# The opening of a hybrid decoder block, put into the planner's list

## The chip, the cores and the metric

The kernel runs on one core of one Trainium2 chip. The metric is the device time of one execution in microseconds (us); lower is better. The core has five instruction streams that run side by side and wait for each other by semaphores: PE (TensorE, the matmuls; weight loads are shown as PEld), DVE (VectorE), ACT (ScalarE), POOL (GpSimd) and SP (SyncE, which only issues DMAs here). An engine takes its instructions strictly in the order written. PE writes into PSUM, eight banks of 128 x 512 float32.

## What is computed

One layer of a decoder block on 256 tokens plus 16 meta tokens (272 rows), 1024 channels, float32:

```python
u = rmsnorm(h, norm_mix_w); p = u @ w_in
p_pool, p_qkv, p_z, p_a, p_b, g_pool, g_dn = split(p)
A = multiscale_pool_branch(p_pool, ...)          # causal windows 2/4/8/16, then a 256x256 product per group
B = gated_deltanet_branch(p_qkv, p_z, p_a, p_b)  # 8 heads x 128, chunked, one triangular solve per chunk
h = h + (sigmoid(g_pool) * A + sigmoid(g_dn) * B) @ w_out
h = h + hierarchical_moe(rmsnorm(h, norm_ffn_w)) # 4 groups x 8 experts of 1024x512, top 1 group, top 2 experts
out = rmsnorm(h, norm_final_w)[:, 16:]
```

From p_a and p_b, 8 columns each, come the decay `g = -exp(a_log) * softplus(p_a + dt_bias)`, its running sum per chunk, and `beta = sigmoid(p_b)`. All heads need them.

## The kernel before, in words

**Stages.** An opening brings x in, normalizes it and turns it into u (channels on partitions, tokens along the row). The mixer then projects u with W_in, 56 tiles of 128 columns, and runs the two branches. The output projection and the router follow. The experts come last: the weights of all 32, 6 MB each, stream through a ring of nine 2 MB chunks.

**Opening, written out by hand.** SP issues the small parameters (L662 to L669: conv_w, three gains, the 16 columns `wab` of W_in for p_a and p_b, the norm gain, a_log and dt_bias), then the first three tiles of W_in (L684), then 4 MB of expert 0 (gate and up, L687) and the final gain. ACT issues both x blocks and the meta tokens (L740, L741). ACT waits for meta, squares x block 0, x block 1 and meta with a sum along the row (L758), and takes the roots (L762, L763). DVE inverts them and scales all three blocks (L1180). PE turns each of eight column groups k of the three blocks by a transpose against the identity (L1625), four PSUM banks in rotation, so that group k waits for `ulo` of k - 4. ACT copies a turned group, multiplied by the norm gain and rounded to float32r, into `uhi` (L779); DVE stores what the rounding lost in `ulo` (L1190). A weight tile is split the same way: ACT rounds it into `whi` (L773, "round"), DVE or POOL writes the rest, `wlo` (L1197 or L1118, "lo"). A product is the sum of three: hi x uhi, hi x ulo, lo x uhi (`parts`, L1627).

PE next forms the gate product (`wab` with u, L1634 to L1637, 24 instructions of L1630), tile 0, the transposes of its result abT (L1655), tile 1, and the sums of the decay (L1663, L1664). DVE and ACT run the gates' chain between them (L782 to L800, L1201 to L1220): add, abs, exp, exp, ln, two multiplications, beta, then the exponentials of the sums. All of that stands ahead of the list on its engine.

**The planner's list.** `plan()` (L109) knows every step of the mixer from tile 2 on: its engine, a cost in us, what it depends on, a due time, whether it takes or frees a PSUM bank, and which table of functions ACT must have loaded. It walks through time and gives each free engine the ready step with the smallest due time (a change of table adds 4 to it, `cost`, L307). A projection tile only starts if two more banks than it needs are free. Head h's steps are due about (h + 3) x 36 us less an offset. The result, `SEQ_OF`, is the order in which every engine's instructions are written. Tiles 0 and 1 stand in it with no cost, since they are written by hand. Tile n can be loaded once the low part of tile n - 3 is made, and rounded once the projection of n - 3 is done (three slots each). The pooling and gate tiles from 3 on have their low part on POOL (`POOL_LO`, L99).

Head h needs in turn: its k, q and v tiles with the causal convolution (three multiply-adds on DVE, L1240, "taps") and silu; sums of squares (L1696); the Gram products (L1705, L1708); transposes (L1711, L1715); a triangular solve by doubling in six levels (L1725 to L1742), each of which goes PE, ACT, PE, DVE; then the chunk recurrence (L1747 to L1774) and a last transpose, oT (L1778). L1786 are the pooling branch's products, L1799 the output projection.

**End of the mixer.** SP loads W_out after the last tile (L692), waits for the eighth oT (L699), loads the first chunk of EARLY (L81, L700), then x again, waits for the last pooling products (L704), and issues the router's parameters and four more chunks (L709). The rest of the ring follows as experts free it.

## Time and profile before

| | us |
|---|---|
| median of 3 runs | 818.84 (817.76 to 822.32) |
| the profiled execution, own time | 820.57 |
| its span (first to last instruction) | 818.8 |
| PE busy in the span | 755.3 (92%) |
| DVE, ACT, POOL busy | 303.1, 306.7, 111.4 |
| DMA over the span | 241.06 MB, mean 294 GB/s |

The profile's page lists busy time by engine and the costliest groups of instructions. The trace behind it answers questions on one stretch: busy time by stage (with PEclk, the clock that TensorE was granted as a share of 2.4 GHz; 0.5 is 1.2 GHz), the timeline, who waited for whom, and the chain of waits, which goes back from the last instruction to what released it. A float32 matmul shows as two instructions, a transpose or a float32r matmul as one. Durations of matmuls include the time through the array, so a row of many overlapping ones is shorter than their sum.

### The profile page before, as it was taken

What the parts mean: (1) busy time and instruction counts of PE and PEld (TensorE: products, weight loads), DVE (VectorE), ACT (ScalarE), POOL (GpSimd) and SP (SyncE); (2) the same over time, 40 slices, a digit from 0 to 9 for tenths busy, and PEclk for the clock granted to TensorE, in tenths of its full rate; (3) what the DMA queues carried; (4) which work ended last, traced back from release to release, by engine and by line L of the source; (5) the groups of instructions that cost most, each with busy time, mean ns of one, the idle gap of its engine ahead of it and who ended that gap; (6) DMA issues with size and microseconds to landing.
All of it is one profiled execution on the core that took longest, in us unless ns stands there. A gap on an engine that the chain in (4) does not pass through costs nothing.

```text
span 818.8 us, 15903 instructions
## 1 busy us (share of the span) xinstructions
PE 755.3 (92%) x6493; PEld 540.8 (66%) x6493; DVE 303.1 (37%) x751; ACT 306.7 (37%) x610; POOL 111.4 (14%) x156
## 2 busy tenths in 40 slices
PE   3889999999999999989999999999998988988894
PEld 1779999999999988475656565655554545555451
DVE  3544767876756752171122122211121121111112
ACT  4654657777667565041222212121212112121113
POOL 4181430340471142000000000000000000000000
PEclk9978999999999999999999999999999999999999
DMA  9424432334244535899999999999999999999992
GB/s 320 138 68 127 131 105 78 104 105 120 78 117 115 144 80 190 334 423 417 426 426 426 423 427 422 425 426 425 425 425 421 426 426 425 424 425 427 422 413 95
DMA packets 84096, 241.06 MB, mean 294 GB/s; under 512 B 7089, under 2 KB 65570, under 8 KB 67506
## 3 DMA queue, kind: packets, MB, share of 16 engines
q1 hardware_dynamic: 83554, 238.34, 74.2%
q10 hardware_dynamic: 464, 1.64, 0.5%
q8 instruction: 54, 0.88, 0.5%
q14 instruction: 24, 0.20, 0.1%
HBM read 238.92 MB, written 1.05 MB: 293 GB/s over the span
## 4 chain that ended last, share of the span: by engine, by line
PE 72%; DMA 15%; SPq 5%; DVE 2%; ACT 2%; issue 1%; POOL 1%; ACTq 0%; DVEq 0%; POOLq 0%
PE banks L1630 23%; PE banks L1918 17%; DMA ring<-in_expert_w_up_dram 14%; PE banks L1969 10%; PE banks L1799 3%; PE banks L1929 3%; PE banks L1860 3%; SPq L635 2%; SPq L641 2%; PE banks L1738 1%; PE banks L1725 1%; ACT bench L970 1%; PE banks L1763 1%; PE banks L1625 1%; PE banks L1742 1%
## 5 line engine op out<-in xcount | busy, mean ns | idle before, releaser
L1918 PE MATMUL banks<-ring,bench 128*64 128x256 f32 x2048 | 229.6, 380 | 17.1 <-DMA ring<-in_expert_w_up_dram 11.5
L1918 PEld LDWEIGHTS banks<-ring,bench 128*64 128x64 f32 x2048 | 149.9, 137 | 105.5 <-issue 25.3
L1630 PE MATMUL banks<-rounded 128*128 128x272 f32 (+2 forms) x1368 | 205.3, 300 | 4.3 <-DVE rounded L1197 2.8
L1630 PEld LDWEIGHTS banks<-rounded 128*128 128x128 f32 (+1 forms) x1368 | 179.7, 193 | 9.6 <-DVE rounded L1197 3.0
L1969 PE MATMUL banks<-ring,bench 128*64 128x512 f32 x512 | 116.9, 598 | 11.6 <-ACT bench L970 11.6
L1544 DVE TENSOR_TENSOR bench<-banks,bench 128x256 f32<-128x256 f32 x32 | 13.6, 424 | 244.6 <-PE banks L1918 180.6
L1969 PEld LDWEIGHTS banks<-ring,bench 128*64 128x64 f32 x512 | 33.9, 136 | 74.1 <-issue 54.2
L981 ACT ACTIVATE ysb<-banks 64x512 f32<-64x512 f32 x63 | 37.3, 592 | 119.4 <-PE banks L1969 118.6
L970 ACT ACTIVATE bench<-banks 128x256 f32<-128x256 f32 x32 | 12.3, 384 | 180.7 <-PE banks L1950 180.7
L773 ACT ACTIVATE rounded<-room 128x1024 fp32r<-128x1024 f32 x56 | 58.7, 1052 | 22.2 <-PE banks L1630 22.1
L1197 DVE TENSOR_TENSOR rounded<-room,rounded 128x1024 fp32r<-128x1024 f32 x42 | 52.8, 1259 | 17.7 <-ACT rounded L773 17.1
L1518 DVE SCALAR_TENSOR_TENSOR ylo<-ysb,bench,yhi 128x512 fp32r<-128x512 f32 x30 | 21.2, 748 | 76.1 <-ACT yhi L988 76.1
L1118 POOL TENSOR_TENSOR rounded<-room,rounded 128x1024 fp32r<-128x1024 f32 x14 | 33.0, 2367 | 76.8 <-ACT rounded L773 76.7
L1240 DVE SCALAR_TENSOR_TENSOR desk<-banks,prmT,desk 128x271 f32<-128x271 f32 (+2 forms) x72 | 35.8, 497 | 11.4 <-ACT desk L810 8.9
L965 ACT ACTIVATE bench<-banks 128x256 f32<-128x256 f32 x32 | 12.3, 385 | 58.5 <-PE banks L1918 58.5
L1509 DVE TENSOR_TENSOR bench<-banks,gain 128x512 f32<-128x512 f32 x32 | 21.8, 690 | 30.3 <-PE banks L1860 29.9
L1860 PE MATMUL banks<-hot,xhi 128*128 128x256 f32 x112 | 29.2, 295 | 0.0
L1799 PE MATMUL banks<-ring,merged 128*128 128x512 f32 x64 | 28.3, 592 | 0.0
L1860 PE MATMUL banks<-hot,xlo 128*128 128x256 f32 x112 | 27.7, 282 | 0.0
L1860 PEld LDWEIGHTS banks<-hot,xhi 128*128 128x128 f32 x112 | 21.2, 189 | 6.3 <-issue 5.8
L1929 PE MATMUL banks<-yhi,give 128*128 128x512 f32 x60 | 25.1, 418 | 0.0
L1929 PE MATMUL banks<-ylo,give 128*128 128x512 f32 x60 | 23.5, 392 | 0.0
(270 smaller groups left out, 818.1 us busy)
## 6 DMA issues: line engine op xcount, KB each, us to landing
ring<-in_expert_w_gate_dram SPq DMA_DIRECT2D x32, 2048.0 KB, 30.0
ring<-in_expert_w_down_dram SPq DMA_DIRECT2D x64, 1024.0 KB, 28.6
ring<-in_expert_w_up_dram SPq DMA_DIRECT2D x31, 2048.0 KB, 31.2
room<-in_w_in_dram SPq DMA_DIRECT2D x56, 512.0 KB, 3.7
ring<-in_w_out_dram SPq DMA_DIRECT2D x8, 512.0 KB, 4.0
ring<-in_expert_w_up_dram SPq DMA_DIRECT2D x2, 1024.0 KB, 37.0
x<-in_x_dram ACTq DMA_DIRECT2D x2, 512.0 KB, 4.6
poolw<-in_pool_w_dram SPq DMA_DIRECT2D x4, 256.0 KB, 4.1
```

Of the source, the lines that this page charges most:

```text
L773: nc.scalar.activation(whi[:, n % HI_SLOTS], win[:, n % WIN_SLOTS].rearrange("p k c -> p (k c)"), ACT.Copy).then_inc(S("whi"), 1)
L981: nc.scalar.activation(ysb[g * SLOTS:(g + 1) * SLOTS, half * 512:(half + 1) * 512], pb[7][half * 64:half * 64 + SLOTS, :], ACT.Copy).then_ ...
L1118: nc.gpsimd.tensor_tensor(wlo[:, lo_slot(n)], w, whi[:, n % HI_SLOTS].bitcast(F32), ALU.subtract).then_inc(S("wlo_pool"), 1)
L1197: V.tensor_tensor(wlo[:, lo_slot(n)], w, whi[:, n % HI_SLOTS].bitcast(F32), ALU.subtract).then_inc(S("wlo"), 1)
L1240: ins = V.scalar_tensor_tensor(acc[:, i, sh:L], p[:, 0:L - sh], prmT[:, tap * 24 + col:tap * 24 + col + 1], acc[:, i, sh:L], ALU.mult, ALU ...
L1509: V.tensor_tensor(xgT[:, q % ROOMS, per * part:per * (part + 1), :], pb[4 + (part if q == 0 and not again else 0)][:].rearrange("p (k s) - ...
L1630: ins = T.matmul(o, a, b[:, k, lo_at:L], start=(k == 0 and n == 0), stop=(k == KT - 1 and n == 2))
L1799: ins = T.matmul(pb[2 * i + half], merged[:, kk, i * P:(i + 1) * P], wout[:, wout_slot(kk), half * 512:(half + 1) * 512], start=(kk == 0), ...
L1860: ins = T.matmul(pb[4][:, k * WIDE:(k + 1) * WIDE], x[:, t, ch:ch + P], hot[:, t, :], start=(t == 0 and x is xhi), stop=(t == TT - 1 and x ...
L1918: ins = T.matmul(pb[5 + c][half * 64:half * 64 + SLOTS, 0:256], xgT[:, q % ROOMS, kt, j * SLOTS:(j + 1) * SLOTS], w[:, kt, half * 256:(hal ...
L1929: ins = T.matmul(pb[2 * t + half], give[:, t * P:(t + 1) * P], y[:, half * 512:(half + 1) * 512], start=False, stop=True, skip_group_check ...
L1969: ins = T.matmul(pb[7][half * 64:half * 64 + SLOTS, :], hT[:, b, side * 64:side * 64 + SLOTS], w[:, side, b, half * 512:(half + 1) * 512], ...
```

## The change

- **Loads.** SP starts with rows 0 to 63 of both x blocks, ACT issues rows 64 to 127. `wab` moves behind tile 0, a_log, dt_bias and the norm gain behind tile 2, each with a semaphore of its own. Gate and up of expert 0 are no longer loaded in one piece each: eight pieces of 32 partitions (512 KB) follow tiles 6 to 13; the final gain follows tile 14.
- **Norm.** ACT squares and roots x block 0, then x block 1, without waiting for meta. DVE makes meta's sum of squares (a 16x1024 product and a sum), ACT its root.
- **Turning.** x is not scaled. DVE scales the identity by each row's 1/rms (`scaled`), and PE multiplies x's columns as weights with it: 24 float32 matmuls in place of 24 transposes, all of block 0 first, then blocks 1 and 2 group by group, into all eight banks.
- **Warming.** PE starts with 12 float32 matmuls of `ones` by `ones` into bank 6, as soon as POOL has set `ones`, which is now its first constant.
- **List.** uhi, ulo, the gate product (`abp`), abT, its transposes (`abt`), the whole gates' chain, and tiles 0 and 1 with their loads, rounds and low parts become steps of `plan()`. All banks begin as taken by the turned groups. Gate steps are due at -40, uhi and ulo at -100. A projection step costs 0.38 or 0.355 instead of 0.355 or 0.335.
- **Low parts.** `POOL_LO` begins at tile 5, so tiles 3 and 4 (P0, P1) have theirs on DVE.

The diff, cut to its core:

```diff
+WARM = 12
+FIRST_PIECE = 6
+PIECE_AT = {n: (i // 4, i % 4) for i, n in enumerate(range(FIRST_PIECE, FIRST_PIECE + 8))}
-POOL_LO = {n for n, (t, j) in enumerate(TILES) if t in ("P", "gA") and 2 <= n < len(TILES) - 2}
+POOL_LO = {n for n, (t, j) in enumerate(TILES) if t in ("P", "gA") and 5 <= n < len(TILES) - 2}
...
+        op(("land", n), "sp", (0.5 if n == 0 else 1.5) if n < WIN_SLOTS else 2.6 if n in PIECE_AT else 1.3, when(*busy, ("land", n - 1) if n else None), n,
+           land=0.2 if n < WIN_SLOTS else 2.5)
+        op(("round", n), "act", 1.06, when(("land", n), ("proj", n - HI_SLOTS, 7) if n >= HI_SLOTS else None, ("round", n - 1) if n else None), d - 8)
...
+    for k in range(KT):
+        op(("uhi", k), "act", 0.5, when(("uhi", k - 1) if k else None), -100 + k)
+        op(("ulo", k), "dve", 0.5, when(("uhi", k), ("ulo", k - 1) if k else None), -100 + k, frees=[("turn", k)])
+        op(("abp", k), "pe", 0.36, when(("ulo", k), ("abp", k - 1) if k else None), -50 + k, gets=("abp",) if k == 0 else None)
+    op(("ea",), "act", 0.22, [], -80, table=EXP, land=0.0)
+    op(("abT",), "act", 0.5, when(("abp", 7)), -40, frees=[("abp",)])
+    op(("abt",), "pe", 0.3, when(("abT",)), -40, gets=("abt",))
+    op(("xa",), "dve", 0.25, when(("abt",)), -40)
+    op(("axp",), "act", 0.75, when(("xa",)), -40, frees=[("abt",)], table=EXP)
+    op(("aln",), "act", 0.25, when(("axp",)), -40, table="ln")
...
+    op(("gamp",), "pe", 0.5, when(("g",)), -40, gets=("gamp",))
+    op(("egam",), "act", 0.6, when(("kdarg",)), -40, frees=[("gamp",)], table=EXP)
...
-    left_banks = set(range(8))
-    holds, where, used = {}, {}, [0] * 8
+    left_banks = set()
+    holds, where, used = {("turn", b): b for b in range(8)}, {}, [0] * 8
...
+        def scaled(i):
+
+            return hn[0:META, 1, P:P + META] if i == 2 else hn[:, i, 0:P]
...
+            for i in range(TT):
+                sp.dma_start(x0[0:64, i, :], x[0, i * P:i * P + 64, :]).then_inc(S(f"x_land{i}"), 16)
...
-            for c in range(2):
-                load_chunk(sp, 0, c)
...
+                if n in PIECE_AT:
+
+                    c, part = PIECE_AT[n]
+                    rows = slice(32 * part, 32 * part + 32)
+                    sp.dma_start(ring[rows, RING_AT[c], :], (gate_v, up_v)[c][0][rows]).then_inc(S(f"first_land{c}"), 16)
...
-                act.dma_start(x0[:, i, :], x[0, i * P:(i + 1) * P, :]).then_inc(S(f"x_land{i}"), 16)
+                act.dma_start(x0[64:128, i, :], x[0, i * P + 64:(i + 1) * P, :]).then_inc(S(f"x_land{i}"), 16)
...
+            V.tensor_tensor(scratch, hn[0:META, 2, :], hn[0:META, 2, :], ALU.mult).then_inc(S("meta_ms"), 1)
+            dve.wait_ge(S("meta_ms"), 1)
+            V.tensor_reduce(small[0:META, MS_, 2:3], scratch, AX.X, ALU.add).then_inc(S("meta_ms"), 1)
...
-                V.tensor_scalar(hn[0:rows, i, :], src, small[0:rows, RS_, i:i + 1], None, ALU.mult).then_inc(S("hn"), 1)
+                V.tensor_scalar(scaled(i), ident[0:rows, 0:rows], small[0:rows, RS_, i:i + 1], None, ALU.mult).then_inc(S("hn"), 1)
...
+            pe.wait_ge(S("consts"), CONSTS["ones"])
+            for _ in range(WARM):
+                T.matmul(pb[6][:, 0:P], ones[:], ones[:], start=True, stop=True)
...
+                return T.matmul(pb[k][:, c0:c0 + rows], src[:, k * P:(k + 1) * P], scaled(i), start=True, stop=True)
...
+            for k in range(KT):
+                pe.wait_ge(S("hn"), 2)
+                turn(k, 1, META + P, P)
+                pe.wait_ge(S("hn"), 3)
+                turn(k, 2, 0, META).then_inc(S("turned"), 1)
```

## Rows read from the trace of the kernel before

**Rows 1.** Busy time by stage, to 327 us: stretch, length, engines busy, PEclk, DMA, GB/s

```profile
32.00:36.00 4.00, 1.17 (x11) 1.01 (x10) 3.14 (x7) 2.79 (x10) 2.53 (x2) 1.00 0.00 0
36.00:40.00 4.00, 4.00 (x23) 4.00 (x22) 2.12 (x5) 2.10 (x4) 0.00 (x0) 0.59 0.47 131
40.00:44.00 4.00, 2.16 (x22) 2.02 (x21) 2.21 (x7) 3.68 (x6) 2.88 (x3) 0.93 0.01 2
44.00:47.00 3.00, 3.00 (x18) 2.98 (x18) 1.90 (x5) 2.55 (x5) 1.65 (x2) 0.51 0.24 58
50.00:54.00 4.00, 1.61 (x59) 1.12 (x57) 1.98 (x6) 3.45 (x6) 3.70 (x5) 0.97 0.02 4
54.00:67.00 13.00, 12.19 (x129) 10.79 (x129) 3.48 (x10) 2.52 (x7) 9.95 (x9) 0.50 0.53 149
80.00:327.00 247.00, 245.75 (x2850) 224.64 (x2849) 162.24 (x397) 167.72 (x341) 79.19 (x89) 1.00 0.40 115
```

**Rows 2.** The same view from 345 us to the end

```profile
345.00:796.00 451.00, 421.20 (x3049) 251.93 (x3049) 100.58 (x262) 90.63 (x176) 0.00 (x0) 1.00 1.01 424
796.00:819.00 23.00, 12.02 (x64) 5.30 (x60) 5.74 (x13) 6.78 (x16) 0.00 (x0) 0.91 0.30 119
```

**Rows 3.** Timeline near 320 us: start, us, engine line op out<-in

```profile
319.07 0.41 PE L1778 MATMUL banks<-ident,desk 96*128 96x96 f32 x3
...
325.61 1.89 PE L1786 MATMUL banks<-desk,poolw 128*128 128x256 f32 x8
...
335.62 0.43 SPq L641 DMA_DIRECT2D ring<-in_expert_w_gate_dram  x1
```

**Rows 4.** Waits of PE to 90 us: us in total, times, longest

```profile
PE banks L1630 <- DVE rounded L1197: 2.8, 1, 2.8
PE banks L1696 <- ACT hall L859: 1.8, 1, 1.8
PE banks L1630 <- POOL rounded L1118: 1.4, 1, 1.4
```

**Rows 5.** Chain of waits to 60 us: start, us, what

```profile
1.72 5.59 DMA room<-in_meta_tokens_dram
...
7.33 1.16 ACT merged L758 x2
...
11.84 2.29 DVE room L1180 x3
...
14.17 6.74 PE banks L1625 x24
20.91 7.08 PE banks L1630 x48
...
28.24 3.21 PE banks L1630 x24
...
43.54 1.03 PE banks L1705 x6
```

**Rows 6.** DMA issues of W_in's tiles and of x: count, KB each, us to landing

```profile
room<-in_w_in_dram SPq DMA_DIRECT2D x56, 512.0 KB, 3.7
...
x<-in_x_dram ACTq DMA_DIRECT2D x2, 512.0 KB, 4.6
```

**Rows 7.** Timeline of the opening: start, us, engine line op out<-in

```profile
13.39 0.73 DVE L1180 TENSOR_SCALAR room<-room,small 16x1024 f32<-16x1024 f32 x1
...
15.18 0.49 ACT L779 ACTIVATE rounded<-banks,prmT 128x272 fp32r<-128x272 f32 x1 [3.56 <-PE banks L1625]
```

**Rows 8.** Costliest groups: line engine op out<-in xcount, busy us, mean ns

```profile
L773 ACT ACTIVATE rounded<-room 128x1024 fp32r<-128x1024 f32 x56 | 58.7, 1052 | 22.2 <-PE banks L1630 22.1
L1197 DVE TENSOR_TENSOR rounded<-room,rounded 128x1024 fp32r<-128x1024 f32 x42 | 52.8, 1259 | 17.7 <-ACT rounded L773 17.1
...
L1118 POOL TENSOR_TENSOR rounded<-room,rounded 128x1024 fp32r<-128x1024 f32 x14 | 33.0, 2367 | 76.8 <-ACT rounded L773 76.7
L1240 DVE SCALAR_TENSOR_TENSOR desk<-banks,prmT,desk 128x271 f32<-128x271 f32 (+2 forms) x72 | 35.8, 497 | 11.4 <-ACT desk L810 8.9
```

More of the change, by code:

```diff
@@ L71 @@
 DESK = 6192
-CONSTS = {n: i + 1 for i, n in enumerate(["ident", "ones", "eps", "abz", "masks", "mups", "kqv_zero"])}
+CONSTS = {n: i + 1 for i, n in enumerate(["ones", "ident", "eps", "abz", "masks", "mups", "kqv_zero"])}
 RINGS = 3
@@ L1631, in parts @@
                 return ins
-            pe.wait_ge(S("wablo"), 1)
-            for k in range(KT):
-                pe.wait_ge(S("ulo"), k + 1)
-                ins = parts(pb[4][0:16, 0:L], wabhi[:, k, :], wablo[:, k, :], k, 0)
-            ins.then_inc(S("ab"), 1)
             def project(n, t, k):
+                if n == 0:
+                    pe.wait_ge(S("ulo"), k + 1)
                 if k == 0:
@@ L1682, in _ @@
                 kind = step[0]
-                if kind == "proj" and step[1] >= 2:
+                if kind == "abp":
+                    k = step[1]
+                    if k == 0:
+                        pe.wait_ge(S("wablo"), 1)
+                        bank(pe, ("abp",))
+                    pe.wait_ge(S("ulo"), k + 1)
+                    ins = parts(pb[WHERE[("abp",)][0]][0:16, 0:L], wabhi[:, k, :], wablo[:, k, :], k, 0)
+                    if k == KT - 1:
+                        fills(ins, ("abp",))
+                if kind == "abt":
+                    taken(pe, ("abp",))
+                    p = bank(pe, ("abt",))
+                    for c in range(NC_):
+                        ins = T.transpose(p[0:CH, 16 * c:16 * c + 16], abT[:, c * CH:(c + 1) * CH], ident[0:16, 0:16])
+                    fills(ins, ("abt",))
+                if kind == "gamp":
+                    pe.wait_ge(S("g"), 1)
+                    pe.wait_ge(S("consts"), CONSTS["masks"])
+                    p = bank(pe, ("gamp",))
+                    T.matmul(p[0:CH, 0:24], uincl[:], plane(G_), start=True, stop=True)
+                    fills(T.matmul(p[:, 32:56], ones[0:CH, :], plane(G_), start=True, stop=True), ("gamp",))
+                if kind == "proj":
                     n, k = step[1:]
@@ L1892, in landed @@
                     short = name is None and c == 1 and e % RINGS == (EXPERTS - 1) % RINGS
-                    loads = ps * (uses(EXPERTS, e % RINGS, RINGS) - short)
+                    if name is None and e == 0 and not again:
+                        pe.wait_ge(S(f"first_land{c}"), 4 * 16)
+                        return
+                    loads = ps * (uses(EXPERTS, e % RINGS, RINGS) - short) - (name is None and e % RINGS == 0)
                     pe.wait_ge(S(name or f"w_land{3 * (e % RINGS) + c}"), 16 * (loads + (e // RINGS + 1)))
```

242 lines of the change are left out of this document (114 added, 128 removed).

## The prediction

> **What bounds it now.** I read the busy time by stage first. PE is 99% busy from 80 to 327 us at the full clock (245.75 of 247), so in that stretch only less PE work would help; before it, it is idle or slow in several stretches [rows 1]. Then the end: the DMA engines are saturated from 345 to 796 (share 1.01, 424 GB/s), and 23 us of tail follow [rows 2]. So the last 480 us are a fixed amount of weight bytes behind a starting point, and what matters is when that stream starts. The timeline shows what starts it: SP issues the first expert chunk after the pooled products at 335.62, and it had to wait until those products (L1786, from 325.61) filled their bank; the eighth oT had come at 319.07 [rows 3]. The products of L1786 stand in PE's list behind all projections. A microsecond that PE gains anywhere ahead of them moves the stream, and the end, by a microsecond, unless head 7's own chain becomes the later of the two; that has 325.61 - 319.07 = 6.5 us of slack now.
>
> What PE loses between 32 and 67 is the other number needed [rows 1]. Idle, as length less busy time: 2.83 (32 to 36) + 1.84 (40 to 44) + 2.39 (50 to 54) + 0.81 (54 to 67) = 7.9 us. The waits name the causes: the low part of tile 2 on DVE (2.8), the squares of head 0 on ACT (1.8), a low part on POOL (1.4) [rows 4]. Slow, as busy time multiplied by what the granted clock lacks: 4.0 x 0.41 + 2.16 x 0.07 + 3.0 x 0.49 + 12.19 x 0.5 = 9.3 us, most of it at the lower level of 1.2 GHz, each time after an idle stretch. Together 17.2 us.
>
> **The change, part by part.** I follow PE to one point: tile 0 and the gate product done and abT turned, which is where tile 1 begins, at 28.24 us in the chain of waits [rows 5].
>
> *Loads.* Half of each x block goes to SP's queue. An x load takes 4.6 us from issue to landing [rows 6], and meta, issued third on ACT, lands at 1.72 + 5.59 = 7.31, which ACT waited for before any square [rows 5]. The 1 MB ahead of meta is the same; the many small pieces of wab are no longer beside it. I put meta at 6.5 (bounds 6.3, its start in the chain and the 4.6 of x, and 7.31). The Trainium skill, page "DMA: Bandwidth & Descriptors", section "Issuing engines are not separate DMA queues", says that loads started by several engines share the same 16 DMA engines and save only the time of initiating them. By that rule the split of x would bring at most one issue, some 0.4 us.
>
> *Norm.* Gone from the path are the square of meta behind those of x on ACT (1.16 for one square) and the scaling of three blocks on DVE, 2.29 [rows 5]. Added on DVE are a 16x1024 product and a 16x1024 sum. Neither is in the trace; the 16x1024 scaling took 0.73 and the 128x1024 subtraction 1.26 [rows 7, 8]. I take 1.2 each, since the subtraction too has two operands in SBUF: 6.5 + 2.4 = 8.9 (bounds 7.8 and 9.8). With 0.4 for a reciprocal and a scaling of 128 columns, an eighth of the 0.8 a block took and fixed cost, the first scaled identity is ready at 9.3. ACT's own squares of x end before that. The third identity waits for meta's root and comes about 1 us later, while PE turns the first block.
>
> *Turning.* 24 transposes (6.74 us, 0.28 each) become 24 float32 products [rows 5]. Three such products of 96 columns, six instructions, took 1.03 us while the clock was mostly low [rows 1, 5], so one of 128 columns costs 1.03 / 3 x 128 / 96 = 0.46 there and half, 0.23, at the full clock. Eight for the first x block lie ahead of the first finished bank: 3.7 or 1.8 us; another and a small one (0.7 or 0.4) free the first uhi. That gives 13.7 or 11.5. I take 12.8, nearer the slow end: the twelve warming products (12 x 0.46 = 5.5 us, from the moment `ones` is set) end between 6 and 7, PE then stands until 9.3, and an idle stretch of 2.8 us was followed by the low clock here [rows 1]. Before, the first uhi was at 15.18 [rows 7]: **2.4 us won** (bounds 0 and 4). The Trainium skill, page "TensorE: Matmul & The Clock Gate", section "Terms", gives the transposing mode as 4 times faster for float32, which speaks against this part. By that rule the 24 turns would take up to 4 x 6.74 = 27 us and the opening would be 20 us longer than now; no row here shows such a ratio.
>
> *From the first uhi to the common point.* Before: 28.24 - 15.18 = 13.1 us; of it PE spent 7.08 on the gate product and tile 0, begun when the turning ended [rows 5]. Now the planner places them. ACT has a gap of 0.1 between two uhi in the planner's time, and the planner is greedy, so ea and three rounds (1.05 each) slip in between them, and three low parts (1.26) between the ulo [rows 8]. The fourth ulo then comes after 4 x 0.5 + 2 x 1.26 and waits, some 5.7 us. A tile asks for three free banks, so tile 0 begins about there; 8 + 5 steps of three instructions at 0.13 (tile 1: 3.21 for 24) are left, 5.2 us, and the turning of abT 0.2. In all 11.1 us: **2.0 won** (bounds -2, if a tile or the biases land late, and 4). The point falls at 23.9 instead of 28.24.
>
> *After it.* The gates' chain is no longer a block that PE waits out; tile 1, tile 2 and then tile 3 lie beside it. The wait of 2.8 for tile 2's low part goes, because that part is made among the ulo. Tiles 3 and 4 have theirs on DVE (1.26 instead of 2.37), which takes the wait for POOL away and costs DVE 2.5 us [rows 4, 8]. What is late next: ACT, which still loads a table for each change of function in the gates' chain, and DVE, which needs 1.26 + 3 x 0.5 = 2.8 us for a tile with taps where PE needs 3.2 [rows 5, 8]. So small waits stay, and head 0's substitution too. I put the losses at 5.5 us, a third of now (bounds 0 and 17.2): **11.7 won**. PE's own work stays the same. The pieces of the first expert add eight issues to SP, each 512 KB or 1.2 us at 424 GB/s, behind a tile's load. A slot has 3 x 3.2 = 9.6 us from free to use and needs 3.7 + 1.05 + 2.37 = 7.1 for load, round and the slower low part [rows 6, 8]; 2.5 us of cover are left for the 1.2. If that cover is gone it is 1.2 for each of eight tiles, 9.6.
>
> Sum: 2.4 + 2.0 + 11.7 = 16.1 us. The profiled execution took 820.57 us (span 818.8), so 804.5 like it; the median of the runs, 818.84, lies 1.7 below it: **803**.
>
> **Rivals.** (a) *Everything fills*: losses fall to about 1, because ready tiles always lie beside the chain: 4.4 + 16.2 = 20.6, 798. For it: three tiles are ready early where there was none; against it: real waits are longer than the planner's 0.1. (b) *The stalls only move along*: head 0's chain still makes PE wait with the clock low and the 17.2 stay: 4.4 won, 814.4. For it: the longest slow stretch, 54 to 67, had only 0.81 of idle in it, and its order of small steps remains. (c) *Head 7 lags*: projections used up early are missing as filling at the end, its oT comes after the products of L1786 and holds SP. Three tiles more, 9.6 us, against 6.5 of slack: 3 to 6 given back, 808. (d) *Slower*: PE's list stalls in the gates' chain, the clock falls, and the small steps of head 0 behind it run at 1.2 GHz without bringing it back. Each 2 us so cost 1. With the idle time of now it decides, against 4.4 + 17.2 = 21.6 won and 4.1 to be seen, from 2 x (21.6 + 4.1 - 7.9) = 36 us at the lower level, where there are some 19 now; at 50 us it is 830. For it: from 54 to 67 the clock stayed low with PE 94% busy [rows 1]. A change that does nothing is excluded by the turning, which waits for shorter work.
>
> **How the numbers follow.** The forecast (10 to 19 won) has 0.50, (a) 0.18, (b) 0.13, (c) 0.12, (d) 0.07. I count 0.5%, 4.1 us, as what a measurement can tell from no change. Faster by more: 0.50 + 0.18 + 0.12 + half of (b) = 0.86; within: the other half, 0.07; slower: 0.07. The range goes from 795, (a) with the better bound of the opening, to 815, (b); (d) and the worse part of (b) are left out.
>
> **What would show it.** Right: the first uhi near 12.8; tile 0 and gate product done by 24; no wait of PE over 1.5 us and no granted clock under 0.9 between 24 and 60; L1786 and SP's next expert load 16 us earlier, at about 310 and 320; 451 us of stream and 23 of tail as now. Wrong: a clock at 0.5 for over 10 us after 24 (b, d), or SP's load waiting for oT 7 (c).

## The result, and the profile after

The changed kernel takes **815.32 us** (median of 10 runs, 811.47 to 817.2) against 820.48 (816.56 to 822.81) of the kernel before on the same chip. The ratio is 0.9943, 95% interval 0.9923 to 0.9962. So it is about 0.6%, some 5 us, faster. The forecast was 803 with a range of 795 to 815: the sign was right, the gain a third of what was expected. The profiled execution has a span of 814.7 us, 4.1 less than before.

First the opening. Timeline and chain of waits of the changed kernel (start, us, what) answer to [rows 5, 7].

```profile
5.69 1.06 ACT L771 ACTIVATE merged<-x 128x1024 f32<-128x1024 f32 x1 [1.24 <-DMA x<-in_x_dram]
8.80 1.28 DVE L1190 TENSOR_TENSOR merged<-room 16x1024 f32<-16x1024 f32 x1 [8.80 <-DMA room<-in_meta_tokens_dram]
10.12 1.21 DVE L1192 TENSOR_REDUCE small<-merged 16x1 f32<-16x1024 f32 x1
11.43 0.30 DVE L1198 TENSOR_SCALAR room<-ident,small 128x128 f32<-128x128 f32 x1
16.62 0.49 ACT L825 ACTIVATE rounded<-banks,prmT 128x272 fp32r<-128x272 f32 x1 [3.26 <-PE banks L1650]
25.44 0.91 DVE L1224 SCALAR_TENSOR_TENSOR rounded<-banks,prmT,rounded 128x272 fp32r<-128x272 f32 x2 [11.68 <-PE banks L1650]
34.80 0.31 PE L1714 MATMUL banks<-ident,abT 16*96 16x16 f32 x3
```

```profile
2.31 6.46 DMA room<-in_meta_tokens_dram
11.79 13.57 PE banks L1650 x48
55.44 7.08 DMA room<-in_w_in_dram
```

Block 0 of x is there at 5.69, but DVE waits for meta until 8.80, so the first scaled identity is begun at 11.43. The turning then takes 13.57 us instead of 6.74. The first `uhi` (L825) starts at 16.62, the first `ulo` (L1224) only at 25.44, behind the last turned group, and abT's transposes, the common point, at 34.80 instead of 27.93, where they began in the kernel before:

```profile
27.93 0.31 PE L1655 MATMUL banks<-ident,abT 16*96 16x16 f32 x3
```

The opening got 6.9 us longer.

Then the stages (stretch, length, busy PE, PEld, DVE, ACT, POOL, PEclk, DMA, GB/s), to be read beside [rows 1, 2].

```profile
11.00:25.00 14.00, 13.21 (x48) 11.15 (x48) 2.22 (x10) 7.99 (x15) 2.08 (x10) 0.50 0.25 58
25.00:31.00 6.00, 4.91 (x21) 3.35 (x22) 5.56 (x9) 0.49 (x1) 0.00 (x0) 0.50 0.38 110
31.00:44.00 13.00, 13.00 (x107) 12.47 (x106) 8.32 (x22) 9.36 (x15) 1.08 (x1) 1.00 0.67 173
44.00:48.00 4.00, 2.87 (x23) 2.65 (x22) 3.72 (x4) 3.94 (x10) 4.00 (x4) 1.00 0.07 16
48.00:60.00 12.00, 12.00 (x140) 11.64 (x140) 9.60 (x20) 9.70 (x17) 8.89 (x10) 1.00 1.11 250
60.00:66.00 6.00, 4.40 (x78) 3.70 (x76) 1.84 (x3) 2.35 (x5) 3.76 (x7) 0.94 1.00 194
66.00:72.00 6.00, 6.00 (x54) 5.37 (x48) 3.07 (x6) 3.39 (x5) 0.00 (x0) 0.50 1.13 188
72.00:80.00 8.00, 8.00 (x107) 7.36 (x107) 4.21 (x12) 3.66 (x8) 0.00 (x0) 1.00 1.15 208
345.00:790.00 445.00, 415.25 (x3001) 248.43 (x3000) 97.00 (x258) 87.19 (x169) 0.00 (x0) 1.00 1.01 424
```

From 11 to 31 the clock is at the lower level, with PE busy throughout the turning. Behind the common point little is lost: idle 1.13 (44 to 48) and 1.60 (60 to 66), slow 6.00 x 0.5 and 4.40 x 0.06, together 6.0 us where there were 17.2 before. The waits of PE (us, times, longest) that answer to [rows 4] show the same; the 2.8 for a low part and the 1.4 for POOL are gone.

```profile
PE banks L1777 <- ACT room L895: 1.6, 1, 1.6
PE banks L1666 <- DVE rounded L1211: 1.1, 1, 1.1
PE banks L1666 <- DVE rounded L1224: 1.1, 2, 0.7
```

The output projection shows where this leaves the rest.

```profile
324.69 19.05 PE L1838 MATMUL banks<-ring,merged 128*128 128x512 f32 x44
...
332.88 1.91 SPq L652 DMA_DIRECT2D ring<-in_expert_w_gate_dram  x1
...
343.77 0.33 SPq L652 DMA_DIRECT2D ring<-in_expert_w_up_dram  x1
```

and in the kernel before:

```profile
327.34 20.76 PE L1799 MATMUL banks<-ring,merged 128*128 128x512 f32 x48
```

It ends at 324.69 + 19.05 = 343.74, against 327.34 + 20.76 = 348.10 before: 4.4 us earlier. SP's first expert load behind the pooled products comes only 2.7 earlier [rows 3], but the load of line L652 that waits for the output projection goes out at 343.77 instead of 348.13, the full 4.4 earlier, and the span became 4.1 shorter. So the end moved with the output projection, and not with that first load as the prediction had it. The weights stream at 424 GB/s as before. From the end of the output projection to the end of the span it is 471.0 us, before 470.7. So the books close: **11.2 us won behind the common point, 6.9 lost ahead of it.**

### The profile page after: what moved, and what is told of

Read it like the earlier page. It is cut to its first block, busy times and chain, and to the rows that moved or that the text cites. A ratio compares the mean times of both kernels' runs of the same rounds, so it can differ in the third digit from the quotient of the medians.

```text
span 814.7 us, 16014 instructions
## 1 busy us (share of the span) xinstructions
PE 764.2 (94%) x6541; PEld 550.8 (68%) x6541; DVE 309.1 (38%) x756; ACT 311.3 (38%) x613; POOL 107.0 (13%) x154
## 3 DMA queue, kind: packets, MB, share of 16 engines
q10 hardware_dynamic: 336, 1.11, 0.5%
## 4 chain that ended last, share of the span: by engine, by line
PE 72%; DMA 16%; DVE 3%; SPq 3%; ACT 2%; issue 1%; POOL 1%; ACTq 0%; DVEq 0%; POOLq 0%
PE banks L1666 20%; PE banks L1960 18%; DMA ring<-in_expert_w_up_dram 15%; PE banks L2011 10%; PE banks L1838 3%; PE banks L1971 3%; PE banks L1899 3%; SPq L646 2%; PE banks L1650 2%; SPq L652 1%; PE banks L1777 1%; PE banks L1764 1%; ACT bench L984 1%; DMA room<-in_w_in_dram 1%; PE banks L1802 1%
## 5 line engine op out<-in xcount | busy, mean ns | idle before, releaser
L1960 PE MATMUL banks<-ring,bench 128*64 128x256 f32 x2048 | 229.4, 380 | 16.6 <-DMA ring<-in_expert_w_up_dram 11.2
L1960 PEld LDWEIGHTS banks<-ring,bench 128*64 128x64 f32 x2048 | 150.1, 137 | 104.7 <-issue 25.3
L1666 PEld LDWEIGHTS banks<-rounded 128*128 128x128 f32 (+1 forms) x1368 | 177.4, 190 | 7.7 <-DVE rounded L1211 1.4
L2011 PE MATMUL banks<-ring,bench 128*64 128x512 f32 x512 | 116.9, 598 | 11.7 <-ACT bench L984 11.7
L1211 DVE TENSOR_TENSOR rounded<-room,rounded 128x1024 fp32r<-128x1024 f32 x44 | 56.1, 1276 | 15.0 <-ACT rounded L785 14.1
L1262 DVE SCALAR_TENSOR_TENSOR desk<-banks,prmT,desk 128x271 f32<-128x271 f32 (+2 forms) x72 | 35.8, 497 | 12.9 <-ACT desk L797 10.8
L1132 POOL TENSOR_TENSOR rounded<-room,rounded 128x1024 fp32r<-128x1024 f32 x12 | 28.5, 2376 | 90.0 <-ACT rounded L785 90.0
L1838 PE MATMUL banks<-ring,merged 128*128 128x512 f32 x64 | 28.4, 592 | 0.0
## 6 DMA issues: line engine op xcount, KB each, us to landing
ring<-in_expert_w_down_dram SPq DMA_DIRECT2D x64, 1024.0 KB, 28.6
```

The source lines that it names most:

```text
L1132: nc.gpsimd.tensor_tensor(wlo[:, lo_slot(n)], w, whi[:, n % HI_SLOTS].bitcast(F32), ALU.subtract).then_inc(S("wlo_pool"), 1)
L1211: V.tensor_tensor(wlo[:, lo_slot(n)], w, whi[:, n % HI_SLOTS].bitcast(F32), ALU.subtract).then_inc(S("wlo"), 1)
L1262: ins = V.scalar_tensor_tensor(acc[:, i, sh:L], p[:, 0:L - sh], prmT[:, tap * 24 + col:tap * 24 + col + 1], acc[:, i, sh:L], ALU.mult, ALU ...
L1666: ins = T.matmul(o, a, b[:, k, lo_at:L], start=(k == 0 and n == 0), stop=(k == KT - 1 and n == 2))
L1838: ins = T.matmul(pb[2 * i + half], merged[:, kk, i * P:(i + 1) * P], wout[:, wout_slot(kk), half * 512:(half + 1) * 512], start=(kk == 0), ...
L1960: ins = T.matmul(pb[5 + c][half * 64:half * 64 + SLOTS, 0:256], xgT[:, q % ROOMS, kt, j * SLOTS:(j + 1) * SLOTS], w[:, kt, half * 256:(hal ...
```

## The experiments

Each kernel differs from the changed one by what its diff shows, except the two that start from the kernel before (h2, h3). Ratios are to the kernel before, run on the same chip with it (medians 818.67 to 819.99; 820.48 for the changed kernel). The kernels did not all run on one chip, so a difference between two medians of the table can be off by 1 to 2 us; between two ratios, 0.001 is 0.8 us. The table gives, of one profiled execution each, the start of abT's transposes, the end of the output projection and what lies between, and then the median of all runs.

| kernel | abT | projection ends | between | median | ratio (95%) |
|---|---|---|---|---|---|
| before | 27.9 | 348.1 | 320.2 | 820.48 | 1 |
| changed | 34.8 | 343.7 | 308.9 | 815.32 | 0.9943 (0.9923 to 0.9962) |
| h3 before, turned by products | 35.1 | 352.4 | 317.3 | 826.63 | 1.0106 (1.0082 to 1.0129) |
| h2 before, low parts on DVE | 28.6 | 351.9 | 323.4 | 822.59 | 1.0033 (1.0011 to 1.0054) |
| e1 DVE's gate moved | 32.7 | 341.7 | 309.0 | 811.43 | 0.9905 (0.9877 to 0.9933) |
| e2 34 warmings | 29.4 | 335.6 | 306.2 | 808.44 | 0.9874 (0.9844 to 0.9905) |
| e3 transposes | 27.5 | 336.4 | 308.9 | 810.08 | 0.9883 (0.9852 to 0.9915) |
| e4 pieces by columns | 33.1 | 341.6 | 308.5 | 813.31 | 0.9908 (0.9874 to 0.9942) |
| f3 meta behind x | 32.0 | 341.8 | 309.8 | 812.2 | 0.991 (0.9886 to 0.9935) |
| f4 low parts on POOL | 29.5 | 345.4 | 315.9 | 818.4 | 0.9986 (0.9968 to 1.0003) |
| g3 no warming | 35.0 | 342.3 | 307.3 | 813.6 | 0.9918 (0.9891 to 0.9945) |
| g4 34 warmings, turned twice | 38.1 | 347.1 | 309.0 | 821.37 | 1.0034 (1.0006 to 1.0063) |
| h1 16-row products last | 28.4 | 337.9 | 309.5 | 809.19 | 0.9877 (0.9856 to 0.9898) |
| f1 e1 + e3 + e4 | 27.2 | 334.7 | 307.4 | 806.79 | 0.9835 (0.9809 to 0.9861) |
| f2 e1 + e2 + e4 | 28.4 | 334.7 | 306.3 | 806.56 | 0.9833 (0.9809 to 0.9858) |
| g1 f1 + 34 warmings | 26.0 | 333.4 | 307.4 | 807.85 | 0.984 (0.9808 to 0.9872) |
| g2 f1 + 30 warmings, meta behind x | 26.7 | 331.4 | 304.7 | 806.08 | 0.9849 (0.9821 to 0.9876) |
| i1 e1 + e4 + h1 | 27.6 | 332.4 | 304.7 | **805.0** | **0.9829** (0.98 to 0.9858) |
| i2 i1 + 34 warmings, meta behind x | 26.4 | 333.9 | 307.6 | 807.51 | 0.9847 (0.982 to 0.9874) |

The moments at which the clock rises and falls differ between executions of the same work: e4 and f4 turn x as the changed kernel does, and abT comes at 33.1 and 29.5 there. Differences under 3 us in the columns of one execution mean little, and even 5 us can be the clock; the medians count.

### DVE's gate, the clock, the form and the pieces

**e1.** DVE waits for all turned groups ahead of its list; the wait moves behind its last `ulo`.

```diff
-            dve.wait_ge(S("turned"), KT)
...
                                            ALU.mult, ALU.subtract).then_inc(S("ulo"), 1)
+                    if k == KT - 1:
+                        dve.wait_ge(S("turned"), KT)
```

> The changed kernel with DVE's wait for all eight turned groups moved from ahead of its list to behind the last ulo. Theory 'gate on DVE' (the wait keeps ulo back from 17 to 25.4 us and is what made the opening 6.8 us longer): first ulo near 17.2, abT turned near 29 instead of 34.8, about 809 to 810 us where the changed kernel has 815.3 (ratio to before 0.987). Theory 'turning' (PE itself is busy with the 24 float32 products until 25.3, so it cannot use an early ulo): only the three gaps of 1.4 us and an earlier rise of the clock go, abT near 32.5, 813 to 814 us (ratio 0.992).

The first `ulo` started at 17.5 instead of 25.4, PE turned as long as before, and abT came 2.1 us earlier; the median fell by 3.9 (3.1 by the ratios, whose intervals just overlap). That lies between the two theories. Most of the opening's length stays, so the gate is one term and PE's turning the larger one.

**e2.** Warming goes on until the turning begins.

```diff
-WARM = 12
+WARM = 34
```

> The changed kernel with 34 warming products instead of 12, so that PE is busy until the first scaled identity is there. Theory 'clock lost in the idle stretch': the clock is at 1.00 from about 5 us on, the 24 turns take 6 to 7 us instead of 13.5, abT near 28, about 809 us (ratio 0.987). Rival 'these products do not raise the clock' (the twelve kept one pace, 0.23 us an instruction, to their end, and the turns did not raise it either): 34 of them last until about 16 us at the low clock, every later step comes 4 us later, about 819 us (ratio 0.999).

Busy PE by stretch (PEclk, DMA, GB/s behind it), e2:

```profile
1.00:5.00 4.00, 3.96 (x18) 1.00 0.61 168
5.00:7.00 2.00, 2.00 (x20) 1.00 0.99 214
12.00:17.00 5.00, 5.00 (x35) 1.00 0.49 111
21.00:25.00 4.00, 3.65 (x16) 0.50 0.38 106
```

The warmings run at 4.5 instructions a microsecond to 5 us and at 10 behind it, while PEclk reads 1.00 in both: at the start the pace tells the level, not the column. The turning took 8.30 us (the first theory had 6 to 7), abT came 5.4 earlier, the median fell by 6.9, as that theory had it. But the clock did not last: it fell at about 19, before PE had stood at all, and stayed at 0.50 to 25 (in f2, below, it fell too, and PE did not stand before or after).

**e3.** x is scaled by DVE again and turned by transposes; the rest stays.

```diff
-                V.tensor_scalar(scaled(i), ident[0:rows, 0:rows], small[0:rows, RS_, i:i + 1], None, ALU.mult).then_inc(S("hn"), 1)
+                V.tensor_scalar(hn[0:rows, i, :], hn[0:META, 2, :] if i == 2 else x0[:, i, :], small[0:rows, RS_, i:i + 1], None, ALU.mult).then_inc(S("hn"), 1)
...
-                return T.matmul(pb[k][:, c0:c0 + rows], src[:, k * P:(k + 1) * P], scaled(i), start=True, stop=True)
+                return T.transpose(pb[k][:, c0:c0 + rows], hn[0:rows, i, k * P:(k + 1) * P], ident[0:rows, 0:rows])
```

> The changed kernel with the turning done as before: DVE scales the three blocks, PE turns them by 24 transposes against the plain identity, into eight banks. Theory 'turning' (the float32 products cost 13.5 us where transposes cost 6.7): the scaling puts about 1.5 us on DVE, the turns take 6.7, the last group is turned near 20.5 instead of 25.3 and abT near 30, about 810.5 us (ratio 0.988). Theory that the products are as good as transposes and only DVE's wait matters: no more than 1 us gained, 814 to 816.

```profile
12.01 6.75 PE banks L1649 x24
```

This is the chain of waits of e3: 6.75 us, as before the change and half of 13.57, with the clock at 0.50. The scaling of 128x1024 cost DVE 0.75 each, and PE began only 0.2 us later for it (12.01 instead of 11.79). The median is 5.2 us lower, as the first theory had it.

**e4.** A piece of the first expert is all 128 partitions by 4 KB instead of 32 partitions by 16 KB.

```diff
-                    rows = slice(32 * part, 32 * part + 32)
-                    sp.dma_start(ring[rows, RING_AT[c], :], (gate_v, up_v)[c][0][rows])...
+                    cols = slice(1024 * part, 1024 * part + 1024)
+                    sp.dma_start(ring[:, RING_AT[c], cols], (gate_v, up_v)[c][0][:, cols])...
```

> The changed kernel with the eight pieces of expert 0 cut by columns (128 partitions x 4 KB) instead of by partitions (32 x 16 KB), the same bytes at the same places. Theory 'narrow pieces are slow' (from 48 to 80 us the DMA engines show a share of 1.11 while they move only some 200 GB/s; tiles land after 9.4 us instead of 3.7): tiles land after 4 to 5 us, PE's wait of 1.6 us at 62 and the stretch at the lower clock from 66 to 72 go, about 811 us (ratio 0.989). Rival 'bytes are bytes': the tiles still wait behind 512 KB each, 815 (ratio 0.994).

DMA issues from 38 to 80 us (count, KB each, us to landing), the changed kernel:

```profile
room<-in_w_in_dram SPq DMA_DIRECT2D x8, 512.0 KB, 9.4
ring<-in_expert_w_gate_dram SPq DMA_DIRECT2D x4, 512.0 KB, 7.4
ring<-in_expert_w_up_dram SPq DMA_DIRECT2D x4, 512.0 KB, 14.9
```

and e4:

```profile
room<-in_w_in_dram SPq DMA_DIRECT2D x8, 512.0 KB, 5.4
ring<-in_expert_w_up_dram SPq DMA_DIRECT2D x4, 512.0 KB, 6.7
ring<-in_expert_w_gate_dram SPq DMA_DIRECT2D x3, 512.0 KB, 5.8
```

Their busy time from 48 to 80 us, the changed kernel first:

```profile
48.00:80.00 32.00, 30.40 (x360) 28.07 (x360) 18.72 (x41) 19.10 (x35) 12.65 (x16) 0.89 1.11 217
```

```profile
48.00:80.00 32.00, 31.80 (x374) 29.39 (x373) 21.89 (x51) 19.23 (x36) 12.31 (x15) 0.91 0.72 227
```

The same bytes per second need a share of 0.72 instead of 1.11 of the DMA engines, and PE gains 1.4 us of busy time. Its wait for ACT in the solve went from 1.6 to 0.2. The median is 2.0 lower, but the intervals overlap. In the profiled execution abT came 1.7 earlier, which the pieces can't have caused, since the first is issued behind it; so the narrow pieces cost between nothing and some 2 us.

### Meta, and the low parts

**f3.** DVE scales for both x blocks first.

```diff
-            dve.wait_ge(S("meta_land"), 16)
...
             for i in range(3):
+                if i == 2:
+                    dve.wait_ge(S("meta_land"), 16)
...
-                if i == 0:
+                if i == 1:
                     dve.wait_ge(S("prmp"), 1)
```

> DVE takes the product and sum of meta behind the scaled identities of both x blocks, and the copy of prmT behind the second; nothing else. Theory 'the opening hangs on meta' (landed 8.8 instead of my 6.5, then 2.5 us on DVE ahead of the first scaled identity): turning begins at 7.5 to 8.5 instead of 11.8, right behind the warming, and ends at 22 to 23.5; abT's transposes near 31.5, total 811 to 813. If the clock rises because PE no longer stands for 5 us ahead of the turning, the turning takes 7 to 9 us, abT comes at 25 to 27 and the total is 806 to 809. Rival 'meta is covered by the low clock anyway': the turning waits for meta inside its second block, ends within 1 us of 25.3, total 814 to 816.

The turning began at 9.62 instead of 11.79 and stood 0.9 us for meta's identity; abT came 2.8 us earlier and the median, 812.2, is 3.1 lower, as the first theory had it, though the intervals of the ratios overlap a little. So meta was most likely a term of its own. The clock stayed at 0.50 to 27 us.

**f4.** The low parts of the wide tiles go to POOL again.

```diff
-POOL_LO = {n for n, (t, j) in enumerate(TILES) if t in ("P", "gA") and 5 <= n < len(TILES) - 2}
+POOL_LO = {n for n, (t, j) in enumerate(TILES) if t in ("P", "gA") and 2 <= n < len(TILES) - 2}
```

> The low parts of the wide tiles among numbers 2 to 4 go to POOL again, as before the change; nothing else. Theory 'low parts on DVE won the wait for POOL' (a part of my 11.7 us after the common point): 1 to 2.5 us slower than the changed kernel, 816.5 to 818, with PE waits for POOL's low parts of over 1 us between 38 and 56. Rival 'DVE is as late as POOL there': within 1 us of 815.3, with the ulo and taps of DVE earlier by what it is spared.

3.1 us slower in the median, a little more than the first theory had, and the place was another. The chain and the waits of f4:

```profile
36.13 4.76 POOL rounded L1132 x2
40.90 9.79 DMA room<-in_w_in_dram
```

```profile
PE banks L1764 <- DVE room L1317: 7.7, 1, 7.7
```

PE did not wait for the low parts. Two of them in a row on POOL held the slot of the next load, and head 0's solve then stood 7.7 us. From abT to the end of the output projection it lost 315.9 - 308.9 = 7.0. That next load took 9.8 us, beside the narrow pieces; what POOL's low parts cost with wide pieces was not run.

**h2.** The same part alone, in the kernel before (the edit of f4 reversed).

> The kernel before, with the low parts of the wide tiles 3 and 4 on DVE as in the changed one, the planner's list made anew with it; nothing else. Theory 'the 11.2 us won behind the common point come from having the opening in the list, the low parts are a small piece of it': 0 to 3 us faster than before (815.5 to 819). Rival 'the low parts are the gain' (undoing them cost the changed kernel 3.1): 4 us or more faster, under 814.5.

3.3 us slower. Neither theory foresaw a loss. The mean granted clock of its twelve runs was 0.975 to 0.989, mostly 0.978, where the kernel before on that chip had 0.981 to 0.992, mostly 0.989; why it was lower is open. So in these two kernels the move to DVE gains where the list has the opening in it and loses where it has not.

### All together, and the clock

**f1, f2.** The edits of e1, e3 and e4; and of e1, e2 and e4.

> Scaling on DVE with 24 transposes, DVE's wait for the turned groups behind its last ulo, and the first expert's pieces as 128 partitions x 4 KB. Theory 'the three terms add up' (turning by a float32 product, DVE's gate, narrow pieces are separate losses): after 815.3, less 5.2 (transposes alone), less 2.0 to 3.9 (gate, columns alone), so 804 to 807, abT's transposes at 25.5 to 27, the waits of 1.0 to 1.6 us of PE between 44 and 72 gone. Rival 'one common loss': the single gains overlap, because each of them only shortens the stretch at the low clock by chance; then 809 to 811 as with the transposes alone.

> The product form kept, but 34 warming products instead of 12, DVE's gate behind its last ulo, pieces as 128 partitions x 4 KB. Theory 'the product form is dear only at the low clock': abT's transposes at 27 to 29, total 803 to 806, at least as good as with transposes. Rival 'the product form is dear at either clock': 2 to 4 us behind the run with the transposes, 808 to 811.

806.79 and 806.56: the gains of e1, e3 and e4 sum to 11.1 and f1 has 8.5 of them, and 34 warmings repair the product form about as well as transposes replace it. For f1 that is the upper end of the first theory's range; for f2 it lies between the ranges of its two, nearer the first.

**g1, g2.** f1 with 34 warmings; f1 with 30 and the edit of f3.

> Transposes, DVE's gate behind its last ulo, pieces by columns, and 34 warming products. Theory 'the turning cannot hold the full clock, whatever ran before it' (in the two runs with 34 warmings the granted clock fell to 0.5 at 18 to 24 us although PE was 100% or nearly busy): abT's transposes at 25 to 27, only 1 to 2 us ahead of the run with 12 warmings, total 804.5 to 806.5. Rival 'it was the float32 products that lost the clock': with transposes it stays at 1.00 from the warming on, tile 0 and the gate product take 6.3 us, abT's at 23 to 24.5, total 802 to 804.

> As the run before it with 30 warmings, and the product and sum of meta on DVE behind the scaling of both x blocks. Theory 'meta was 2.5 us of the opening': with PE free at 9.5 to 10 it turns at once instead of at 12, the transposes of the 16 rows still wait for meta at about 12.5, in the first group that needs them; abT's 0.5 to 2 us earlier than in the run before, total 803 to 805.5. Rival 'the first group waits for meta in any case': abT's within 0.3 us of the run before, the same total.

807.85 and 806.08, no better than f1 (one of g1's six times, 1902.8, stands alone, and its cause is not known). The first theory of g1 had the fall of the clock right, and of g2 the wait for meta in the first group; both totals are a little above its ranges. abT came 1.2 us earlier in g1, and the clock fell at about 16 us, with transposes as it had with products; PE had stood 1.5 us just before, so this does not clear the products. In g2 PE stood 3.3 us for meta's identity, all that the earlier start had brought.

**g3.** `WARM = 0`.

> The changed kernel without its 12 warming products; nothing else. Theory 'the twelve warmings end 5 us too early and bring nothing': turning begins at 11.8 at the lower pace, total 814 to 816.5, within 1 us of 815.3. Rival 'they start the count of the clock early': without them the lower pace lasts longer, abT's later than 36, total 817 to 820. Second rival 'they harm, because after them the clock is taken away for the idle stretch': the pace rises some 6 us into the turning as in the kernel before, abT's at 29 to 31, total 810 to 812.

```profile
11.74 13.58 PE banks L1650 x48
```

```profile
12.00:25.00 13.00, 13.00 (x48) 1.00 0.19 43
```

The same 13.58 us of turning (chain of g3, then its busy PE), at a PEclk of 1.00. The median, 813.6, is within 2 us of the changed kernel, on the faster side. So the twelve warmings bring nothing, and again 1.00 in the column is the lower pace, as long as nothing has run at the higher one.

**g4.** 34 warmings, and a first pass of all 24 products ahead of the real one.

```diff
+            pe.wait_ge(S("hn"), 3)
+            pe.wait_ge(S("prmT"), 1)
+            for k in range(KT):
+                for i, c0, rows in ((0, META, P), (1, META + P, P), (2, 0, META)):
+                    turn(k, i, c0, rows)
```

> 34 warming products, and PE turns everything twice by products (24 float32 products more, each group three products in a row; the first pass waits for all three scaled identities); other parts as changed. It measures the disputed price. Theory 'dense turning by float32 products does not hold the full clock': within either pass the pace falls from 0.74 us a group to 1.2 and stays there to the end of the second pass, and recovers only 2 to 4 us into tile 0; turning in all 17 to 22 us, total 9 to 13 us over the 808.4 with 34 warmings. Rival 'the fall at 18 to 24 is a matter of the moment, not of the work': the pace falls for some 6 us and comes back inside the second pass; turning in all 13 to 16 us, total 6 to 8 us over 808.4.

```profile
13.00:25.00 12.00, 12.00 (x79) 1.00 0.10 21
25.00:29.00 4.00, 4.00 (x18) 0.71 0.00 0
29.00:33.00 4.00, 2.92 (x14) 0.50 0.09 13
33.00:37.00 4.00, 4.00 (x31) 0.93 1.08 312
```

Turning took 16.5 us in all, between the two theories: the full pace until about 26, then a fall, and recovery only in tile 0. What makes the clock fall stays open. The total, 12.9 over e2, agrees with the first theory, but is more than the 8.7 of abT; of the rest, 2.8 lie between abT and the end of the output projection, and its causes were not followed.

### The form by itself, and the order of the products

**h3.** In the kernel before, 24 products with the same operands instead of the transposes.

```diff
-                    ins = T.transpose(pb[k % 4][:, c0:c0 + rows], hn[0:rows, i, k * P:(k + 1) * P], ident[0:rows, 0:rows])
+                    ins = T.matmul(pb[k % 4][:, c0:c0 + rows], hn[0:rows, i, k * P:(k + 1) * P], ident[0:rows, 0:rows], start=True, stop=True)
```

> The kernel before, its 24 transposes against the identity replaced by 24 float32 products with the same operands; nothing else. It measures the form alone. Theory 'a float32 product is two instructions and costs twice a transpose at the lower pace': the turning of 6.74 us becomes 11.5 to 14, tile 0 and all behind it later by 5 to 7, total 823 to 826. Rival 'PE has the room': DVE's low parts and ACT's uhi already hold the turning back from the fifth group on, so 2 to 4 us more, total 820 to 823.

Groups of PE from 13 us to the end of the turning (busy, mean ns), the kernel before and h3:

```profile
L1625 PE MATMUL banks<-ident,room 128*128 128x128 f32 x16 | 5.5, 448 | 5.4 <-DVE room L1180 5.4
L1625 PE MATMUL banks<-ident,room 16*128 16x16 f32 x8 | 2.3, 284 | 0.0
```

```profile
L1625 PE MATMUL banks<-ident,room 128*128 128x128 f32 x32 | 9.8, 461 | 5.4 <-DVE room L1180 5.4
L1625 PE MATMUL banks<-ident,room 16*128 16x16 f32 x16 | 4.8, 380 | 0.0
```

The turning takes 13.56 us instead of 6.74, and the median rises by 7.4, to just over the first theory's range. This is the cleanest reading of the price, because nothing else in the kernel was changed. (abT came 7.2 later; in the profiled execution, the fastest of the six, the output projection ended only 4.3 later.) The eight products of only 16 rows have 4.8 us of busy time, where the eight transposes had 2.3; these times overlap with the others'.

**h1.** The changed kernel with the 16-row products behind all others.

```diff
                 turn(k, 1, META + P, P)
-                pe.wait_ge(S("hn"), 3)
+            pe.wait_ge(S("hn"), 3)
+            for k in range(KT):
                 turn(k, 2, 0, META).then_inc(S("turned"), 1)
```

> The changed kernel with all eight products of the second x block ahead of all eight 16-row products, instead of in turn; the number of products is the same. The alternating group took 1.26 us at the lower pace, of it 0.54 the 16-row product. Theory 'each product costs its own weights, whatever stands beside it': turning 13.0 to 13.6 us as now, total 815 to 817 (the first uhi later by some 5 us). Rival 'it is the alternation that costs': without it the 128-column products take 0.52 as in block 0 and the small ones 0.3 or less; turning 10 to 11 us, total 812 to 815.

Median 809.19, 6.1 lower, better than either theory. Turning took 7.84 us, partly because the clock rose at about 16. The full pace allows a comparison without it: the timeline of e2 with the products in turn, and of h1.

```profile
14.26 0.49 PE L1650 MATMUL banks<-room,x 128*128 128x128 f32 x2
14.68 0.39 PE L1650 MATMUL banks<-room 16*128 16x16 f32 x2
15.00 0.49 PE L1650 MATMUL banks<-room,x 128*128 128x128 f32 x2
```

```profile
17.62 1.95 PE L1650 MATMUL banks<-room 16*128 16x16 f32 x16
```

A pair in turn takes 15.00 - 14.26 = 0.74 us. Eight small products in a row take 1.95, 0.24 each, and 16 large ones in a row took 14.72 - 11.05 = 3.67 in i2 (both lines below are i2's), 0.23 each.

```profile
11.05 3.75 PE L1651 MATMUL banks<-room,x 128*128 128x128 f32 x32
14.72 1.95 PE L1651 MATMUL banks<-room 16*128 16x16 f32 x16
```

So 0.27 of 0.74 is the alternation itself, at this pace 2.2 us over eight pairs. The weight loads show a part of it. In the changed kernel, at the lower pace, they stand 0.23 us ahead of each small product, 1.8 us in all (the line below); in e2, at the full pace, 0.12 us, and in h1's row of small products not at all.

```profile
L1650 PEld LDWEIGHTS banks<-room 16*128 16x128 f32 x16 | 4.0, 308 | 1.8 <-issue 1.8
```

The rest of h1's 6.1 us came with the earlier rise of the clock; whether the new order brings that rise, or it was the moment, no run decides, since it also rose at 15 to 16 in e4 and f4 with the old order. In i1 it rose early again.

**i1, i2.** h1's order with the edits of e1 and e4; and with 34 warmings and f3's order on DVE besides.

> The product form kept, all eight 16-row products behind the eight of the second x block, DVE's gate behind its last ulo, pieces by columns, 12 warmings. Theory 'the alternation was the dear part' (0.74 us a group at the full pace against 0.22 + 0.25 = 0.47 in two rows; 1.26 at the lower): turning 8 to 10.5 us at either pace of its start, abT's at 26 to 28.5, total 804 to 807, as good as with transposes (806.8). Rival 'the last run but two was 6 us faster by the moment at which its clock rose, 16 us': turning 12 to 13.6, total 808 to 811.

> As the run before it, with 34 warmings and meta's product and sum behind the scaling of both x blocks. Theory 'the pieces of the opening add up': turning in 5 to 7 us from 11 on, tile 0 and gate product in 7 to 8, abT's at 24 to 25.5, total 801 to 804. Rival 'a floor at 806': every combination so far ended there, with a fall of the clock between 65 and 75 us or ahead of tile 0; then 805 to 807.

i1, with 805.0 us, has the lowest median of all and the product form kept; its turning took 7.5 us, the clock rising between 15 and 16. That is a little less than its first theory's 8 to 10.5, and the total is in its range. i2 was no better, as its rival had it: with everything earlier, PE waited 1.9 us for `ulo` and the clock fell ahead of tile 0. Of the differences among f1, f2, g1, g2, i1 and i2 none exceeds their intervals: they stand at 805 to 808.

## Why the sign was right and the size wrong

**Loads: wrong by 2.3 us.** I put meta at 6.5, since I took wab's small pieces to be in its way. It landed at 8.8: ACT issued it at 2.31 instead of 1.72, and it took 6.46 us instead of 5.59. A half x block took 5.2 us to land where a whole one took 4.6 [rows 6], so the split seems to have brought nothing; no run has it alone. That agrees with the rule of the Trainium skill that the prediction cites (page "DMA: Bandwidth & Descriptors", section "Issuing engines are not separate DMA queues"), that loads of several engines share the same DMA engines. Even the upper bound, 7.31, was too early.

**Norm: right.** 1.28 and 1.21 for meta's product and sum, forecast 1.2 each. But they stood ahead of x's own scaling for no reason of the data. f3 puts them behind, and its median is 3.1 lower.

**Turning: the step that failed.** The unit price was nearly right for block 0: 0.52 each against 0.46. For the other groups I counted a large product and a small one as 0.7 or 0.4; they took 1.26 at the lower pace. I priced a 16-row product by its 16 columns, as next to nothing, and it costs as much as a large one: 0.24 in a row at the full pace against 0.23, and 0.54 in the alternation at the lower pace. Both load 128 columns of weights, and in h1's row the weight loads were busy for 1.86 of the 1.95 us; that they set the price is my reading, which no run tests alone. I stopped the sum at the first `uhi`, as if the other seven groups ran beside ACT for nothing. And I let the clock recover, though nothing in the trace of before showed it to do so under such products. The first `uhi` came 3.8 us later than forecast; 2.5 of it is the later start of the turning (11.79 instead of 9.3), and 2.3 of that is meta. In place of a part that won 2.4 us the runs show one that costs: 6.8 us more of turning, worth 5.2 in the median when it is undone (e3) and 7.4 when it is put into the kernel before by itself (h3). The Trainium skill, page "TensorE: Matmul & The Clock Gate", section "Terms", gives the transposing mode as 4 times faster for float32. The runs show 2.0 (13.56 to 6.74, h3). Its direction was the warning, and I weighed it only by the ratio, which no row showed.

**From the first uhi to the common point: wrong by 7.3 us.** Forecast 11.1, measured 35.04 - 16.62 = 18.4. Two causes: the turning above, and a wait that I did not count, DVE's for all turned groups ahead of its list. It is an old line. In the kernel before the hand-written `ulo` stood ahead of it; with `ulo` in the list, all of them lie behind it. Moving it gives abT 2.1 us and the total 3.9.

**Behind the point: right.** Forecast 17.2 down to 5.5, 11.7 won; measured 17.2 down to 6.0 by the same sum, 11.2 won, and 320.17 - 308.94 = 11.2 by the end of the output projection. It is the list and the low parts together: with the low parts back on POOL (f4) 7.0 of it is lost in the profile and 3.1 in the median, and the low parts alone in the kernel before (h2) lose 3.3. How much the list gives alone was not separated further.

**Pieces: wrong mechanism.** I priced them by bytes, 1.2 us each. They were a load on DMA engines, share 1.11 at 217 GB/s, and with them a tile's load took 9.4 us instead of 3.7. The slot's cover of 2.5 us was gone, but only one wait of 1.6 came of it, not 9.6.

**The sum.** Forecast 4.4 won in the opening; 6.8 lost by the same point (28.24 to 35.04). That is 11.2 of the 11.7 us by which the 16.1 differs from the 4.4 that the projection gained. Rival (b), 814.4, gave nearly the measured time for the wrong reason: its stalls did not move along, and its 4.4 in the opening did not come. Rival (c) did not decide: SP's expert load follows the pooling products, as before. Of (d), the long stretch at the lower clock did come, but at 11 to 31 us, ahead of the place I had given it. Rival (a), that nearly all stalls go, came closer to the stretch behind the point than (b): 6.0 us were left, between its 1 and the 17.2. i1 shows that 805 was to be had from this change: the forecast described a kernel that needed three more edits.

## What to carry to other kernels

Do not price a small matmul by its columns alone, and look at what it alternates with: the eight 16-row products took 8 x 0.54 = 4.3 us of the turning at the lower pace, and their place in the order was worth 2.2 us at the full one (both estimates from the rows above). When an order goes from by hand to a planner, read every wait that stands ahead of the lists, since the planner does not know it; one cost 4 us. And follow a moved opening to the point where both kernels have done the same work, with the measured pace, before booking a gain behind it.

## What the runs showed of the hardware that was not expected

- PEclk reads 1.00 from the start of the trace, but the pace is the lower one until it first doubles: 18 instructions in 4 us and then 20 in 2 (e2); 48 turning instructions in 13.58 us at 1.00 (g3), in 13.57 at 0.50 (changed).
- Busy work does not hold the full clock for certain. It fell at about 26 us in g4 with PE busy since 13, at about 18 in f2 with PE busy throughout, and at about 20 in e4 with PE busy since 12; it rose during the turning, at 14 to 16, in e4, f4, h1 and i1, and not until 31 in the changed kernel, with PE busy from 11.8 to 25.3. Twelve warmings that end 5 us early change nothing (g3).
- Beside loads of 512 KB onto 32 partitions the tiles of W_in landed in 9.4 us; beside the same bytes onto 128 partitions in 5.4.
- A large and a small float32 product in turn took 0.74 us, 0.27 more than the same two in rows of their kind.
